# The down projection of a gated MLP: raw float32 strips in two column halves of the array, in place of split strips

## Chip, cores and metric

One Trainium2 chip, all 8 cores, one launch. Every core computes 64 of the 512 tokens on its own; the cores don't talk to each other. The metric is the device time of the slowest core in microseconds, as the median of several executions.

## What is computed

One decoder layer on 512 tokens of width 1024: three kinds of self-attention, cross-attention into 256 memory tokens, and a gated MLP with a short causal convolution, each followed by a layer norm. The part that the change touches is the last one:

```python
u = x @ w_up                                  # 1024 -> 2 x 2816
u = causal_depthwise_conv(u, width=3) + conv_b
g, val = split(u)
y = (gelu(g) * val) @ w_down                  # 2816 -> 1024
x = layer_norm(ALPHA * x + y)
```

## The kernel before, in words

**Weights come as a stream.** All weight matrices are cut into 130 strips of 128 x 1024 float32 (512 KB). SyncE issues their loads in one fixed order, `UNITS`, into 21 buffers (13 of `ring`, 4 of `extra`, later two halves each of `prob_rows` and `forget_rows`). `place_units` decides ahead of time which buffer a strip gets: the one that `released_at` says comes free first. Each load waits until the strip that had the buffer before is done with it (`load`), and SyncE takes the loads strictly in order.

**Two ways to multiply a strip.** A *split* strip is rounded by ScalarE into a high part (`round_strip`, L1150), VectorE subtracts to get the low part (`split_low`, L1476), and TensorE makes three products of one-pass type (fp32r): high x high, high x low, low x high. Its buffer is free once the low part is made. A *native* strip is multiplied as it stands in float32; its buffer is free once TensorE has used it (`direct_used`). `is_native` says which strips are native: of the up strips of a group, quarters 0 and 2. There are eight pairs of buffers for high and low parts (`LATE_PARTS`), so split strip n+8 can be rounded once TensorE is done with split strip n.

**The MLP stage.** `GROUPS` = 11 groups i of 256 hidden columns: four up strips each (`up`, numbers 4i to 4i+3), evacuated by ScalarE (`keep_up`, L1385), turned by TensorE (`turn_up`, L1083), convolved by ScalarE and VectorE (`first_taps` L1394, `convolve` L1831 and L1835), gelu (L1403), product (`gate`, L1843), and then two down strips (`down`) for each group, `DOWN_LAG` = 3 groups later. The stream's order follows: four up strips of group i, then the two down strips of group i-3. TensorE's order in loop i is: up quarters 0 and 1 of group i, `turn_up(i-1)`, quarters 2 and 3, down strips of group i-3. `turn_up(i-1)` waits for `keep_up(i-1)`.

**ScalarE's order** in loop i is written out by hand, and an engine takes its instructions in order: `first_taps(i-1, 0)`, then `round_ahead("up", 4i+1)`, `first_taps(i-1, 1)`, `keep_up(i)`, `round_ahead("up", 4i+3)`, `gelus(i-1)`, and `round_ahead` for the two down strips. `round_ahead` rounds not the strip that it names, but the split strip eight places after it, and waits for that strip's load:

```python
n = SPLIT_OF[UNIT_AT[kind, j]] + LATE_PARTS
if n < N_SPLIT:
    round_strip(n)
```

VectorE has the same order with `split_ahead`. In the MLP stage of before, four strips of each group are split (two up, two down), so eight places are two groups. The first eight split strips of the stage (up strips 1 to 15) are rounded ahead of the loops.

**The down product before.** The gated values are rounded and split too (`gate_high` L1407, `gate_low` L1848) into `gated`, 64 high and 64 low columns for each strip. For strips 0 to 17 one product with 128 columns (high and low values side by side, L1098) and one with 64 (L1104) for each half of 512 output columns; for the last four, three with 64 (L1102, L1104). ScalarE copies the low sums out (L1448), VectorE adds them to the residual (L1892); at the end there is one add and one statistics instruction for each half (L1898, L1899), then the norm.

Of the kernel before, what the change touches and what calls it, by code (L numbers as in the profile page):

```python
# [22 lines left out]
F32 = mybir.dt.float32  # L23
# [6 lines left out]
P = 128  # L30
# [50 lines left out]
WARM_START, WARM_NORMS = 9, (5, 9)  # L81
LOW_TILES = FT - 4
UNITS = [("k", n) for n in range(4)] + [("v", n) for n in range(4)] + [("q", n) for n in range(KT)]
# [18 lines left out]
def is_native(kind, n):  # L102

    return kind == "up" and n % 4 in NATIVE_QUARTERS or kind == "mq" and n in NATIVE_QUERIES

# [177 lines left out]
def build_layer(nc, stream, x_window, x_query, mem_rows, mem_cols, params, tables, last_norm, gate_sums, out):  # L283
# [8 lines left out]
    with ctx:  # L292
# [72 lines left out]

        gated = sb("gated", [P, FT, 2 * OWN], F32R)

# [10 lines left out]
        xp_t = forget_rows[:, MT * MEM_HEADS * NQ:2 * MT * MEM_HEADS * NQ].rearrange("p (m q) -> p m q", m=MT)  # L378
        c1, c2, c3 = 2 * 4 * OWN, 2 * 6 * OWN, 2 * 8 * OWN
        conv = bias_rows[:, 0:c1].rearrange("p (s g q) -> p s g q", s=2, g=4)  # L380
        gelu = bias_rows[:, c1:c2].rearrange("p (s g q) -> p s g q", s=2, g=2)
        gate_out = bias_rows[:, c2:c3].rearrange("p (s g q) -> p s g q", s=2, g=2)
        up_out = tab[:, 0:2, :]

        weighted = gated[:, :, :].rearrange("p f q -> p (f q)")
        weighted_hi = weighted[:, 0:2 * KT * NQ].rearrange("p (k q) -> p k q", k=KT)
# [9 lines left out]
        gain_rows = mem_tok[0:OWN, :, :]  # L396
        down_low = mem_q_flat[0:OWN, 0:D]
        small = den[:, 0:16]
# [105 lines left out]
        gate_made = sem("gate_made")  # L504
        gate_hi_done = sem("gate_hi_done")
        gate_lo_done = sem("gate_lo_done")
        res_turned = sem("res_turned")
        res_evac = sem("res_evac")
        res_made = sem("res_made")
        down_low_out = sem("down_low_out")  # L510
        down_summed = sem("down_summed")
# [135 lines left out]
        def _(pe):  # L647
# [438 lines left out]

            def down(i, halves=(0, 1)):

                n = SPLIT_OF[UNIT_AT["down", i]]
                parts_wait(pe, n)
                pe.wait_ge(gate_lo_done, i // 2 + 1)
                for h in halves:
                    cs = slice(512 * h, 512 * (h + 1))
                    bank = DOWN_BANKS[h]
                    if i < LOW_TILES:
                        pe.matmul(ps[:, bank, :], gated[:, i, :], part(True, n)[:, cs], start=(i == 0), stop=False,  # L1098
                                  skip_group_check=True)
                    else:  # L1100
                        for g in range(2):
                            pe.matmul(ps[0:OWN, bank, :], gated[:, i, g * OWN:(g + 1) * OWN], part(True, n)[:, cs],  # L1102
                                      start=False, stop=False, skip_group_check=True)
                    mm = pe.matmul(ps[0:OWN, bank, :], gated[:, i, 0:OWN], part(False, n)[:, cs], start=False,  # L1104
                                   stop=(i == FT - 1), skip_group_check=True)
                return mm

            for i in range(GROUPS):
                for q in range(4):
                    if q == 0 and i >= 2:  # L1110
                        pe.wait_ge(up_evac, i - 1)
                    if i == 0 and q in NATIVE_QUARTERS:
                        pe.wait_ge(ln_out[1], q + 1)
                    elif i == 0:
                        pe.wait_ge(in_hi_done[1], SPLIT_QUARTERS.index(q) + 1)
                    up(i, q)
                    if q == 1 and i >= 1:
                        turn_up(i - 1)
                if i == 0:

                    for k in range(KT):
                        mm = pe.transpose(ps[0:OWN, RES_BANKS[k // 4], (k % 4) * P:(k % 4 + 1) * P],
                                          x1[:, k, HALO:NQ], ident[:, :])
                    mm.then_inc(res_turned, 1)
                if i >= DOWN_LAG:
                    for j in range(2):
                        down(2 * (i - DOWN_LAG) + j).then_inc(split_used, 1)
            turn_up(GROUPS - 1)
            for i in range(2 * (GROUPS - DOWN_LAG), FT - 2):
                down(i).then_inc(split_used, 1)  # L1130

            for h in range(2):
                down(FT - 2, (h,))
                down(FT - 1, (h,)).then_inc(down_summed, 1)

        @block.scalar
        def _(act):
# [266 lines left out]

            def gate_high(i):
                act.wait_ge(gate_made, i + 1)
                act.activation(gated[:, 2 * i:2 * i + 2, 0:OWN], gate_out[:, i % 2, :, :], ACT.Copy)\  # L1407
                    .then_inc(gate_hi_done, 1)

            def round_ahead(kind, j):  # L1410
# [7 lines left out]
            for i in range(GROUPS):  # L1418
                round_ahead("up", 4 * i)
                if i >= 2:  # L1420
                    gate_high(i - 2)
                if i >= 1:
                    first_taps(i - 1, 0)
                round_ahead("up", 4 * i + 1)
                if i >= 1:
                    first_taps(i - 1, 1)
                round_ahead("up", 4 * i + 2)
                keep_up(i)
                if i == 0:
                    act.wait_ge(res_turned, 1)  # L1430
                    for h in range(2):
                        act.activation(x2_tok[:, 512 * h:512 * (h + 1)], ps[0:OWN, RES_BANKS[h], :], ACT.Copy)\
                            .then_inc(res_evac, 1)
                    act.preload_act_table_set("gelu_apprx_tanh_and_others")
                round_ahead("up", 4 * i + 3)
                if i >= 1:
                    gelus(i - 1)
                if i >= DOWN_LAG:
                    for j in range(2):
                        round_ahead("down", 2 * (i - DOWN_LAG) + j)  # L1440
            gate_high(GROUPS - 2)
            first_taps(GROUPS - 1, 0)
            first_taps(GROUPS - 1, 1)
            gelus(GROUPS - 1)

            act.wait_ge(split_used, SPLIT_OF[UNIT_AT["down", LOW_TILES - 1]] + 1)
            for h in range(2):
                act.activation(down_low[:, 512 * h:512 * (h + 1)], ps[OWN:2 * OWN, DOWN_BANKS[h], :], ACT.Copy)\  # L1448
                    .then_inc(down_low_out, 1)
            gate_high(GROUPS - 1)  # L1450
            act.preload_act_table_set("natural_log_exp_and_others")
            find_rstd(2, OWN)
        @block.vector
        def _(vec):
# [383 lines left out]
            def gate(i):  # L1838
                vec.wait_ge(gelu_done, i + 1)
                vec.wait_ge(value_conv, i + 1)  # L1840
                if i >= 2:
                    vec.wait_ge(gate_hi_done, i - 1)
                vec.tensor_tensor(gate_out[:, i % 2, :, :], gelu[:, i % 2, :, :], conv[:, i % 2, 2:4, :], ALU.mult)\  # L1843
                   .then_inc(gate_made, 1)

            def gate_low(i):
                vec.wait_ge(gate_hi_done, i + 1)
                vec.tensor_tensor(gated[:, 2 * i:2 * i + 2, OWN:], gate_out[:, i % 2, :, :],  # L1848
                                  gated[:, 2 * i:2 * i + 2, 0:OWN].bitcast(F32), ALU.subtract).then_inc(gate_lo_done, 1)

# [14 lines left out]
            for i in range(GROUPS):  # L1865
                split_ahead("up", 4 * i)
                if i >= 2:
                    gate_low(i - 2)
                split_ahead("up", 4 * i + 1)
# [6 lines left out]
                if i >= 1:  # L1876
                    gate(i - 1)
                if i >= DOWN_LAG:
                    split_ahead("down", 2 * (i - DOWN_LAG))
                    split_ahead("down", 2 * (i - DOWN_LAG) + 1)  # L1880
            gate_low(GROUPS - 2)
            gates(GROUPS - 1)
            values(GROUPS - 1)
            gate(GROUPS - 1)
            gate_low(GROUPS - 1)


            vec.wait_ge(res_evac, 2)
            for h in range(2):
                cs = slice(512 * h, 512 * (h + 1))  # L1890
                vec.wait_ge(down_low_out, h + 1)
                vec.scalar_tensor_tensor(x2_tok[:, cs], x2_tok[:, cs], ALPHA, down_low[:, cs], ALU.mult, ALU.add)\  # L1892
                   .then_inc(res_made, 1)
            for h in range(2):
                cs = slice(512 * h, 512 * (h + 1))
                vec.wait_ge(res_made, h + 1)
                vec.wait_ge(down_summed, h + 1)
                chain(vec.tensor_tensor(y_tok[:, cs], x2_tok[:, cs], ps[0:OWN, DOWN_BANKS[h], :], ALU.add))  # L1898
                vec.bn_stats(stats[0:OWN, h, :], y_tok[:, cs]).then_inc(ln_stats[2], 1)  # L1899
# [133 lines left out]
```

## Time and profile before

| | us |
|---|---|
| median of 3 runs | 342.76 (342.67 to 342.96) |
| profiled execution, its own time | 342.79 |
| its span (first to last instruction, slowest core) | 341.0 |
| spans of the eight cores | 339.2 to 341.0 |
| TensorE busy in the span | 324.1 (95%) |
| VectorE, ScalarE busy | 216.9, 183.5 |

The span leaves 1.8 us of the execution's own time outside it. Times within the profile count from the start of the span, on the slowest core. TensorE's busy time is the time in which a matmul is in flight; matmuls overlap, so the distance between the starts of two neighbours says what one costs.

### The profile page before, as it was taken

What the parts mean: (1) busy time and instruction counts of PE and PEld (TensorE: products, weight loads), DVE (VectorE), ACT (ScalarE), POOL (GpSimd) and SP (SyncE); (2) the same over time, 40 slices, a digit from 0 to 9 for tenths busy, and PEclk for the clock granted to TensorE, in tenths of its full rate; (3) what the DMA queues carried; (4) which work ended last, traced back from release to release, by engine and by line L of the source; (5) the groups of instructions that cost most, each with busy time, mean ns of one, the idle gap of its engine ahead of it and who ended that gap; (6) DMA issues with size and microseconds to landing.
All of it is one profiled execution on the core that took longest, in us unless ns stands there. A gap on an engine that the chain in (4) does not pass through costs nothing.

```text
span 341.0 us, 4765 instructions; the slowest of 8 cores (339.2 to 341.0 us)
## 1 busy us (share of the span) xinstructions
PE 324.1 (95%) x1689; PEld 222.2 (65%) x1689; DVE 216.9 (64%) x441; ACT 183.5 (54%) x334; POOL 30.8 (9%) x23
## 2 busy tenths in 40 slices
PE   6799999999999999999899999899999999999991
PEld 5587778666676777656569999776444555555550
DVE  2741342748579357579813448778865788888876
ACT  2743131755355244396215557573677777777770
POOL 0039705080000000000000000000000000000000
PEclk9599999999999999999999999999999999999997
DMA  6999966495100031377999951999999999999001
GB/s 164 322 276 344 331 225 194 138 272 193 57 0 2 0 123 64 123 252 244 278 330 343 329 201 24 315 319 322 333 324 309 338 336 336 346 280 354 13 0 32
DMA packets 21094, 74.90 MB, mean 220 GB/s; under 512 B 2373, under 2 KB 2501, under 8 KB 20685
## 3 DMA queue, kind: packets, MB, share of 16 engines
q1 hardware_dynamic: 20618, 71.43, 65.0%
q10 hardware_dynamic: 453, 3.17, 3.3%
q8 instruction: 13, 0.21, 0.3%
q14 instruction: 10, 0.08, 0.1%
HBM read 74.32 MB, written 0.27 MB: 219 GB/s over the span
## 4 chain that ended last, share of the span: by engine, by line
PE 85%; DVE 7%; issue 2%; DMA 2%; ACT 1%; SPq 0%; DVEq 0%; ACTq 0%
PE ps L678 14%; PE ps L696 12%; PE ps L739 12%; PE ps L1056 11%; PE ps L1072 9%; PE ps L931 4%; PE ps L772 4%; PE ps L991 2%; PE ps L806 2%; PE ps L942 2%; DMA ring<-stream 2%; PE ps L1104 2%; PE ps L1098 2%; PE ps L975 2%; PE ps L787 2%
## 5 line engine op out<-in xcount | busy, mean ns | idle before, releaser
L1150 ACT ACTIVATE w_hi<-ring 128x1024 fp32r<-128x1024 f32 x51 | 52.8, 1054 | 34.7 <-PE ps L678 14.5
L1476 DVE TENSOR_TENSOR w_lo<-ring,w_hi 128x1024 fp32r<-128x1024 f32 x42 | 51.8, 1255 | 12.8 <-ACT w_hi L1150 12.3
L678 PE MATMUL ps<-x_hi,w_hi 128*128 128x512 f32 x64 | 27.1, 423 | 4.1 <-DVE x_lo L1494 4.1
L1227 ACT ACTIVATE prob_rows<-prob_rows,neg_max 66x512 f32<-66x512 f32 x20 | 14.4, 722 | 23.1 <-DVE neg_max L1598 23.1
L1056 PE MATMUL ps<-ring,tab_rows 128*66 128x512 f32 x56 | 26.4, 593 | 0.0
L678 PE MATMUL ps<-x_lo,w_hi 128*128 128x512 f32 x64 | 26.0, 406 | 0.0
L678 PE MATMUL ps<-x_hi,w_lo 128*128 128x512 f32 x64 | 25.9, 405 | 0.0
L696 PE MATMUL ps<-w_hi,x_hi 128*128 128x512 f32 x64 | 25.9, 405 | 0.0
L696 PE MATMUL ps<-w_lo,x_hi 128*128 128x512 f32 x64 | 25.0, 390 | 0.0
L696 PE MATMUL ps<-w_hi,x_lo 128*128 128x512 f32 x64 | 24.9, 390 | 0.0
L617 POOL TENSOR_TENSOR w_lo<-ring,w_hi 128x1024 fp32r<-128x1024 f32 x9 | 21.4, 2403 | 26.8 <-ACT w_hi L1150 26.8
L1527 DVE TENSOR_TENSOR k_lo<-ps,k_hi 128x512 fp32r<-128x512 f32 x8 | 5.5, 692 | 27.5 <-ACT k_hi L1156 27.5
L1598 DVE CUSTOM_DVE_ANT_0 prob_rows<-ps,bias_rows 66x512 f32<-66x512 f32 x20 | 13.4, 683 | 11.6 <-issue 11.3
L1394 ACT ACTIVATE bias_rows<-ps,cols 128x64 f32<-128x64 f32 x44 | 15.3, 404 | 9.3 <-PE ps L1083 9.3
L678 PEld LDWEIGHTS ps<-x_hi,w_hi 128*128 128x128 f32 x64 | 12.7, 198 | 10.9 <-DVE x_lo L1494 4.1
L1476 DVE TENSOR_TENSOR w_lo_more<-ring,w_hi_more 128x1024 fp32r<-128x1024 f32 x14 | 17.0, 1220 | 3.6 <-ACT w_hi_more L1150 3.6
L696 PEld LDWEIGHTS ps<-w_hi,x_hi 128*128 128x128 f32 x64 | 12.0, 188 | 5.3 <-issue 2.9
L1150 ACT ACTIVATE w_hi_more<-ring 128x1024 fp32r<-128x1024 f32 x14 | 14.6, 1047 | 0.0
L678 PEld LDWEIGHTS ps<-x_hi,w_lo 128*128 128x128 f32 x64 | 12.6, 197 | 2.9
L1476 DVE TENSOR_TENSOR w_lo_last<-ring,w_hi_last 128x1024 fp32r<-128x1024 f32 x10 | 12.1, 1221 | 3.4 <-ACT w_hi_last L1150 3.4
L1072 PE MATMUL ps<-w_hi,in_hi 128*66 128x512 f32 x24 | 14.2, 594 | 0.0
L678 PEld LDWEIGHTS ps<-x_lo,w_hi 128*128 128x128 f32 x64 | 12.6, 197 | 2.5
(262 smaller groups left out, 724.3 us busy)
## 6 DMA issues: line engine op xcount, KB each, us to landing
ring<-stream SPq DMA_DIRECT2D x97, 512.0 KB, 13.0
extra<-stream SPq DMA_DIRECT2D x18, 512.0 KB, 13.1
forget_rows<-stream SPq DMA_DIRECT2D x7, 512.0 KB, 13.9
prob_rows<-stream SPq DMA_DIRECT2D x6, 512.0 KB, 14.0
x_raw<-x_window SPq DMA_DIRECT2D x8, 256.0 KB, 7.9
ring<-stream SPq DMA_DIRECT2D x4, 256.0 KB, 7.6
mem_t<-mem_cols ACTq DMA_DIRECT2D x1, 1024.0 KB, 11.9
mem_tok<-mem_rows ACTq DMA_DIRECT2D x1, 1024.0 KB, 16.0
```

The costliest lines, as they stand in the source:

```text
L617: pool.tensor_tensor(part(False, n), slot(u), part(True, n).bitcast(F32), ALU.subtract).then_inc(part_lo_pool, 1)
L678: mm = pe.matmul(ps[:, bank, :], w[:, rows], x[:, k, :], start=(k == 0 and t == 0), stop=(k == KT - 1 and t == 2))
L696: mm = pe.matmul(ps[:, tok, :], x[:, 2 * q + k, ts], w[:, cs], start=(q == 0 and k == 0 and t == 0), stop=(q == 3 and k == 1 and t == 2))
L739: mm = pe.matmul(ps[0:width, banks[h], :], x[:, n, 0:width], w[:, cs], start=(n == 0 and t == 0 and fresh), stop=(n == KT - 1 and t == 2))
L772: mm = pe.matmul(ps[0:NQ, S_BANK[m], :], q[rows, kt, :], k[rows, kt, :], start=(t == 0), stop=(t == 2))
L931: mm = pe.matmul(ps[:, MEMQ_BANKS[j % 2], h * NQ:h * NQ + WIDE], slot(u)[:, c:c + P], act_flat[:, f * NQ:f * NQ + WIDE], start=(k == 0), s ...
L1056: mm = pe.matmul(ps[0:NQ, UP_BANKS[i % 2], :], x1[:, k, 0:NQ], slot(u)[:, cs], start=(k == 0), stop=(k == KT - 1))
L1072: mm = pe.matmul(ps[0:NQ, UP_BANKS[i % 2], :], x[:, k, 0:NQ], w[:, cs], start=(k == 0 and t == 0), stop=(k == KT - 1 and t == 2))
L1150: act.activation(part(True, n), slot(u), ACT.Copy).then_inc(part_hi, 1)
L1227: act.activation(row, row, ACT.Exp, bias=neg_max[:, m:m + 1], scale=-1.0, accum_out=den[:, m:m + 1]).then_inc(exp_done, 1)
L1394: ins = act.activation(conv[:, i % 2, j, :], ps[:, UP_T_BANKS[g][i % 2], j % 2 * NQ + HALO:(j % 2 + 1) * NQ], ACT.Identity, bias=col(COL_C ...
L1476: vec.tensor_tensor(part(False, n), slot(u), part(True, n).bitcast(F32), ALU.subtract)\
```

## The change

Down strips become native: they are neither rounded nor split, and neither are the gated values, which `gate` now writes straight into `gated` as float32. TensorE takes two down strips together (`down_pair`): strip i goes to PSUM partitions 0 to 63 (columns 0 to 63 of the array), strip i+1 to partitions 64 to 127 of the same bank. The two partial sums are added at the end by VectorE, which now has three instructions for each half: residual plus first sum, plus second sum, statistics. `gate_high`, `gate_low` and the copy of low sums go. `LATE_PARTS` stays eight, and `round_ahead` is unchanged. `gated` moves to another place in SBUF.

```diff
-LOW_TILES = FT - 4
 def is_native(kind, n):
-    return kind == "up" and n % 4 in NATIVE_QUARTERS or kind == "mq" and n in NATIVE_QUERIES
+    return kind == "down" or kind == "up" and n % 4 in NATIVE_QUARTERS or kind == "mq" and n in NATIVE_QUERIES
...
-            def down(i, halves=(0, 1)):
...
+            def down_pair(i, h):
+                cs = slice(512 * h, 512 * (h + 1))
+                for j in range(2):
+                    u = UNIT_AT["down", i + j]
+                    if h == 0:
+                        pe.wait_ge(slot_loaded[SLOT[u]], 16 * LOADS[u])
+                        pe.wait_ge(gate_made, i // 2 + 1)
+                    mm = pe.matmul(ps[OWN * j:OWN * (j + 1), DOWN_BANKS[h], :], gated[:, i + j, :], slot(u)[:, cs],
+                                   start=(i == 0), stop=(i == FT - 2), skip_group_check=True)
                 return mm
...
                 if i >= DOWN_LAG:
-                    for j in range(2):
-                        down(2 * (i - DOWN_LAG) + j).then_inc(split_used, 1)
+                    down_pair(2 * (i - DOWN_LAG), 0)
+                    down_pair(2 * (i - DOWN_LAG), 1).then_inc(direct_used, 2)
...
-                if i >= 2:
-                    gate_high(i - 2)
...
-                if i >= DOWN_LAG:
-                    for j in range(2):
-                        round_ahead("down", 2 * (i - DOWN_LAG) + j)
-            gate_high(GROUPS - 2)
...
-            for h in range(2):
-                act.activation(down_low[:, 512 * h:512 * (h + 1)], ps[OWN:2 * OWN, DOWN_BANKS[h], :], ACT.Copy)\
-                    .then_inc(down_low_out, 1)
-            gate_high(GROUPS - 1)
...
-                vec.tensor_tensor(gate_out[:, i % 2, :, :], gelu[:, i % 2, :, :], conv[:, i % 2, 2:4, :], ALU.mult)\
+                vec.tensor_tensor(gated[:, 2 * i:2 * i + 2, :], gelu[:, i % 2, :, :], conv[:, i % 2, 2:4, :], ALU.mult)\
                    .then_inc(gate_made, 1)
...
-                if i >= DOWN_LAG:
-                    split_ahead("down", 2 * (i - DOWN_LAG))
-                    split_ahead("down", 2 * (i - DOWN_LAG) + 1)
...
-                chain(vec.tensor_tensor(y_tok[:, cs], x2_tok[:, cs], ps[0:OWN, DOWN_BANKS[h], :], ALU.add))
+                chain(vec.scalar_tensor_tensor(y_tok[:, cs], x2_tok[:, cs], ALPHA, ps[0:OWN, DOWN_BANKS[h], :], ALU.mult,
+                                               ALU.add))
+                chain(vec.tensor_tensor(y_tok[:, cs], y_tok[:, cs], ps[OWN:2 * OWN, DOWN_BANKS[h], :], ALU.add))
```

## Rows read from the trace of the kernel before

**Rows 1.** The page: busy time by engine; DMA share in 40 slices.
```profile
PE 324.1 (95%) x1689; PEld 222.2 (65%) x1689; DVE 216.9 (64%) x441; ACT 183.5 (54%) x334; POOL 30.8 (9%) x23
...
DMA  6999966495100031377999951999999999999001
```
**Rows 2.** The chain that ended last, 225 to 341: start, us, what.
```profile
262.41 0.25 PE ps L1083 x4
...
295.56 0.24 PE ps L1083 x4
295.81 1.72 PE ps L1056 x4
297.52 1.38 PE ps L1072 x6
...
300.74 1.72 PE ps L1056 x4
```
**Rows 3.** Groups by line and shape, 220 to 341.
```profile
L1056 PE MATMUL ps<-ring,tab_rows 128*66 128x512 f32 x56 | 26.4, 593 | 0.0
L1476 DVE TENSOR_TENSOR w_lo<-ring,w_hi 128x1024 fp32r<-128x1024 f32 x17 | 20.4, 1222 | 4.7 <-ACT w_hi L1150 4.2 <-PE ps L739 0.5
L1150 ACT ACTIVATE w_hi<-ring 128x1024 fp32r<-128x1024 f32 x16 | 16.4, 1048 | 0.0
...
L1098 PE MATMUL ps<-w_hi,gated 128*128 128x512 f32 x16 | 6.3, 392 | 0.0
L1102 PE MATMUL ps<-w_hi,gated 128*64 128x512 f32 x16 | 5.0, 395 | 0.2 <-DVE gated L1848 0.2
```
**Rows 4.** Timeline of TensorE, 74.2 to 75.8.
```profile
74.37 0.39 PE L696 MATMUL ps<-w_hi,x_lo 128*128 128x512 f32 x1
74.69 0.46 PE L772 MATMUL ps<-k_hi,q_hi 32*66 32x512 f32 x2
```
**Rows 5.** Timeline of ScalarE in loop 6, 287 to 292.
```profile
288.21 1.05 ACT L1150 ACTIVATE w_hi<-prob_rows 128x1024 fp32r<-128x1024 f32 x1
289.16 0.70 ACT L1394 ACTIVATE bias_rows<-ps,cols 128x64 f32<-128x64 f32 x2
290.66 0.69 ACT L1385 ACTIVATE tab_rows<-ps,cols 66x512 f32<-66x512 f32 x1 [0.80 <-PE ps L1072]
```
**Rows 6.** Issues of up strips 25, 33 and 41 on SyncE's queue.
```profile
248.93 0.77 SPq L569 DMA_DIRECT2D ring<-stream  x1
266.06 0.50 SPq L569 DMA_DIRECT2D prob_rows<-stream  x1
282.96 0.44 SPq L569 DMA_DIRECT2D extra<-stream  x1
```
**Rows 7.** DMA view, issue to landing: one issue at 197.3, then those three.
```profile
ring<-stream SPq DMA_DIRECT2D x1, 512.0 KB, 4.5
ring<-stream SPq DMA_DIRECT2D x1, 512.0 KB, 14.7
prob_rows<-stream SPq DMA_DIRECT2D x1, 512.0 KB, 17.4
extra<-stream SPq DMA_DIRECT2D x1, 512.0 KB, 19.4
```
**Rows 8.** Busy by stretch: PE, PEld, DVE, ACT, POOL, clock, DMA share, GB/s.
```profile
270.00:285.00 15.00, 15.00 (x61) 7.86 (x59) 11.74 (x27) 11.03 (x20) 0.00 (x0) 1.00 1.01 338
```
**Rows 9.** Timeline of the end, 318 to 341.
```profile
325.44 0.41 PE L1083 MATMUL ps<-ident,tab_rows 66*128 66x66 f32 x4
...
327.14 1.28 ACT L1394 ACTIVATE bias_rows<-ps,cols 128x64 f32<-128x64 f32 x4
...
329.58 0.29 DVE L1843 TENSOR_TENSOR bias_rows<-bias_rows 128x128 f32<-128x128 f32 x1
...
332.01 0.39 PE L1104 MATMUL ps<-w_lo,gated 128*64 128x512 f32 x1
...
332.51 0.68 DVE L1898 TENSOR_TENSOR mem_t<-mem_t,ps 64x512 f32<-64x512 f32 x1 [0.62 <-PE ps L1104]
...
334.61 0.69 DVE L1899 BATCH_NORM_STATS2 den<-mem_t 64x6 f32<-64x512 f32 x1
```

More of the change, by code:

```diff
@@ L364, in build_layer @@
         mem_q = mem_q_flat[:, :].rearrange("p (k q) -> p k q", k=KT)
-        gated = sb("gated", [P, FT, 2 * OWN], F32R)
+        weighted = sb("weighted", [P, 4 * KT * NQ], F32R)
+        gated = mem_q_flat[:, 0:FT * OWN].rearrange("p (f q) -> p f q", f=FT)
         x1 = tab_rows[:, 2 * SEQ:2 * SEQ + KT * NX].rearrange("p (k q) -> p k q", k=KT)
@@ L378, in build_layer @@
         xp_t = forget_rows[:, MT * MEM_HEADS * NQ:2 * MT * MEM_HEADS * NQ].rearrange("p (m q) -> p m q", m=MT)
-        c1, c2, c3 = 2 * 4 * OWN, 2 * 6 * OWN, 2 * 8 * OWN
+        c1, c2 = 2 * 4 * OWN, 2 * 6 * OWN
         conv = bias_rows[:, 0:c1].rearrange("p (s g q) -> p s g q", s=2, g=4)
         gelu = bias_rows[:, c1:c2].rearrange("p (s g q) -> p s g q", s=2, g=2)
-        gate_out = bias_rows[:, c2:c3].rearrange("p (s g q) -> p s g q", s=2, g=2)
         up_out = tab[:, 0:2, :]
-        weighted = gated[:, :, :].rearrange("p f q -> p (f q)")
         weighted_hi = weighted[:, 0:2 * KT * NQ].rearrange("p (k q) -> p k q", k=KT)
@@ L396, in build_layer @@
         gain_rows = mem_tok[0:OWN, :, :]
-        down_low = mem_q_flat[0:OWN, 0:D]
         small = den[:, 0:16]
@@ L504, in build_layer @@
         gate_made = sem("gate_made")
-        gate_hi_done = sem("gate_hi_done")
-        gate_lo_done = sem("gate_lo_done")
         res_turned = sem("res_turned")
         res_evac = sem("res_evac")
-        res_made = sem("res_made")
-        down_low_out = sem("down_low_out")
         down_summed = sem("down_summed")
@@ L1085, in turn_up @@
                 mm.then_inc(up_turned, 1)
-            def down(i, halves=(0, 1)):
[L1091 to L1105, printed above, removed]
+            def down_pair(i, h):
[7 more added lines that the diff above has]
+                                   start=(i == 0), stop=(i == FT - 2), skip_group_check=True)
                 return mm
@@ L1125, in _ @@
                 if i >= DOWN_LAG:
-                    for j in range(2):
-                        down(2 * (i - DOWN_LAG) + j).then_inc(split_used, 1)
+                    down_pair(2 * (i - DOWN_LAG), 0)
+                    down_pair(2 * (i - DOWN_LAG), 1).then_inc(direct_used, 2)
             turn_up(GROUPS - 1)
-            for i in range(2 * (GROUPS - DOWN_LAG), FT - 2):
-                down(i).then_inc(split_used, 1)
+            for i in range(2 * (GROUPS - DOWN_LAG), FT - 2, 2):
+                down_pair(i, 0)
+                down_pair(i, 1).then_inc(direct_used, 2)
             for h in range(2):
-                down(FT - 2, (h,))
-                down(FT - 1, (h,)).then_inc(down_summed, 1)
+                down_pair(FT - 2, h).then_inc(down_summed, 1)
         @block.scalar
@@ L1403, in gelus @@
                 act.activation(gelu[:, i % 2, :, :], conv[:, i % 2, 0:2, :], ACT.Gelu_apprx_tanh).then_inc(gelu_done, 1)
[L1405 to L1408, printed above, removed]
             def round_ahead(kind, j):
@@ L1444, in _ @@
             gelus(GROUPS - 1)
-            act.wait_ge(split_used, SPLIT_OF[UNIT_AT["down", LOW_TILES - 1]] + 1)
-            for h in range(2):
-                act.activation(down_low[:, 512 * h:512 * (h + 1)], ps[OWN:2 * OWN, DOWN_BANKS[h], :], ACT.Copy)\
-                    .then_inc(down_low_out, 1)
-            gate_high(GROUPS - 1)
             act.preload_act_table_set("natural_log_exp_and_others")
@@ L1840, in gate @@
                 vec.wait_ge(value_conv, i + 1)
-                if i >= 2:
-                    vec.wait_ge(gate_hi_done, i - 1)
-                vec.tensor_tensor(gate_out[:, i % 2, :, :], gelu[:, i % 2, :, :], conv[:, i % 2, 2:4, :], ALU.mult)\
+                vec.tensor_tensor(gated[:, 2 * i:2 * i + 2, :], gelu[:, i % 2, :, :], conv[:, i % 2, 2:4, :], ALU.mult)\
                    .then_inc(gate_made, 1)
[L1846 to L1849, printed above, removed]
             def split_ahead(kind, j):
@@ L1866, in _ @@
                 split_ahead("up", 4 * i)
-                if i >= 2:
-                    gate_low(i - 2)
                 split_ahead("up", 4 * i + 1)
@@ L1877, in _ @@
                     gate(i - 1)
-                if i >= DOWN_LAG:
-                    split_ahead("down", 2 * (i - DOWN_LAG))
-                    split_ahead("down", 2 * (i - DOWN_LAG) + 1)
-            gate_low(GROUPS - 2)
             gates(GROUPS - 1)
@@ L1884, in _ @@
             gate(GROUPS - 1)
-            gate_low(GROUPS - 1)
             vec.wait_ge(res_evac, 2)
@@ L1890, in _ @@
                 cs = slice(512 * h, 512 * (h + 1))
[L1891 to L1896, printed above, removed]
                 vec.wait_ge(down_summed, h + 1)
-                chain(vec.tensor_tensor(y_tok[:, cs], x2_tok[:, cs], ps[0:OWN, DOWN_BANKS[h], :], ALU.add))
+                chain(vec.scalar_tensor_tensor(y_tok[:, cs], x2_tok[:, cs], ALPHA, ps[0:OWN, DOWN_BANKS[h], :], ALU.mult,
+                                               ALU.add))
+                chain(vec.tensor_tensor(y_tok[:, cs], y_tok[:, cs], ps[OWN:2 * OWN, DOWN_BANKS[h], :], ALU.add))
                 vec.bn_stats(stats[0:OWN, h, :], y_tok[:, cs]).then_inc(ln_stats[2], 1)
```

## The prediction, on record before the changed kernel ran

> **What bounds the kernel now.** I read the page first: TensorE has a matmul in flight for 95% of the span, and in the tenths the DMA engines are nearly full from the 26th slice of 8.5 us to the 37th [rows 1]. Two engines may bind, so the question is which one ends the waits of the MLP stage. The chain of waits answers it: through the loops it is TensorE alone, one matmul after another [rows 2]. Loop 7 shows a period: quarter 0 and 1, the turn (0.24), quarter 2 (1.72), quarter 3 (1.38 for six one-pass products), the two down strips, next loop. From the end of quarter 3 at 297.52 + 1.38 = 298.90 to 300.74 the down strips take 1.84. A loop is 2 x (1.72 + 1.38) + 0.24 + 1.84 = 8.28.
>
> ScalarE and VectorE are off that chain. What I looked for next is how far they run ahead of the stream of strips. In loop 6 ScalarE rounds up strip 33 at 288.21 [rows 5]. That strip was issued at 266.06 and took 17.4 to land [rows 6, 7]: it had been there since 283.46, 4.75 us before it was wanted. That lead is all. The DMA engines are busy throughout at 338 GB/s [rows 8]. Up strip 25 landed at 248.93 + 14.7 = 263.63 and up strip 41 at 282.96 + 19.4 = 302.36 [rows 6, 7]: 24 strips of the stream in 38.7 us, 1.61 each, so 9.7 for the six of a group, against TensorE's 8.28. The stream is slower than TensorE and lives on what was loaded before.
>
> **TensorE's part of the change.** A float32 quarter is two products in 1.72, four records [rows 2], so a product is 0.86 in two records of 0.43; a one-pass product is 1.38 / 6 = 0.23. A pair of down strips was 8 x 0.23 = 1.84, and 12 x 0.23 = 2.76 for the last two pairs (L1098, L1102 [rows 3] show the shapes). Now it is four float32 products, 64 columns each: 3.44 one after another, 1.72 if the column halves run side by side. No row of before has two column halves next to each other. The nearest row is of row tiles: the score products with 32 rows come as two in 0.46, where one alone is 0.39 [rows 4], so matmuls in different tiles of the array do overlap. The read rate doesn't forbid it either: two float32 records, each 512 columns in 0.43, ask for as many columns per us as one one-pass product in 0.23. I take full overlap. Entering the tiles costs a little: 74.37 to 74.69 is 0.32 where neighbours stand 0.23 apart [rows 4], 0.1 more, and I charge it going in and coming out: 1.92 for a pair. Bounds: 1.72 and, one after another with the switches, 3.6. So a pair costs 0.08 more than before, not less, except for the last two.
>
> The Trainium skill, "TensorEngine Tiling (Array Packing)", Key Properties, says both things: tiles load weights and multiply independently, and changing the tiling mode drains TensorE. The overlap and the 0.1 in [rows 4] agree with it, for row tiles. "TensorE: Matmul & The Clock Gate", Part 3, gives 2.38 times for three column tiles, 0.79 of ideal; as an estimate from that page a pair would be 3.44 / (2 x 0.79) = 2.2 and the sum below 1.8 longer.
>
> **The work that goes.** 22 roundings of 1.05 on ScalarE and 22 subtractions of 1.22 on VectorE [rows 3] go, 23 and 27 us, and the rounding of the gated values. I cost it at nothing: none of it stands on the chain, TensorE's queue covers it. What they do in the freed time is wait, as follows.
>
> **What moves without being edited: the look-ahead.** `round_ahead` names the split strip eight places on. With four split strips a group that was two groups on; with two (the down strips have left the list) it is four. So in loop i ScalarE now waits for up strip 4(i+4)+1, then for 4(i+4)+3. In loop 6 that is up strip 41 instead of 33, and it lands at 302.36 where ScalarE came for its strip at 288.21. ScalarE takes its instructions in order, and behind this wait stand `first_taps(5, 1)`, `keep_up(6)` and the gelu; VectorE stands behind it with `convolve`. TensorE waits for `keep_up(6)` in `turn_up(6)`, which began at 295.56 [rows 2]. Now: 302.36 + 1.05 rounding + 0.70 taps + 0.69 copy [rows 5] + some 0.2 of hand-over = 305.0. That is 9.4 late. The first heavy case is loop 2: up strip 25 at 263.63 makes `keep_up(2)` ready at 266.3, and `turn_up(2)` began at 262.41: 3.9. From there each loop goes at the stream's 9.7, up to loop 6, the last that rounds ahead.
>
> Does the stream keep its pace? It is the same bytes in the same order. Buffers of down strips now come free later, at use; by the rule of `place_units` up 36 now gets the buffer of up 33 and so can go out about 283.46 + 1.05 + 1.22 + 0.2 = 285.9. It is five strips on, due at 283.46 + 5 x 1.61 = 291.5, 5.6 later. A load into a drained queue took 4.5 [rows 7]. So the queue stays fed, with about 1 us to spare. Bounds: at 338 GB/s a strip is 1.55, and up 41 lands 24 x 0.06 = 1.5 earlier; if the queue ran dry by 1 us in three loops, 3 later. The clock is at 1.00, the 2.4 GHz level, in the MLP stage [rows 8]; should the waits lower it in between, a loop of 8.36 in a period of 9.7 has the time.
>
> **The end.** Up to `turn_up(10)`, at 325.44 [rows 9], four more pairs at +0.08: +0.4 (rounded up). From that turn to the first half's sum it was 332.40 - 325.44 = 6.96; now 0.25 and two and a half pairs, 0.25 + 4.8 = 5.05: -1.9. The gate of group 10 doesn't hold it up: from the taps' start to the product's end it was 329.87 - 327.14 = 2.73, about 3.1 after the turn now that no rounding stands ahead of the taps, and the two pairs ahead take 3.84. Then VectorE: from the sum to the second statistics' end it was 335.30 - 332.40 = 2.90. Now two chains of three, 0.70 (taken like L1898) + 0.68 + 0.69 [rows 9], one behind the other: 4.14 + 0.26 of hand-over = 4.4: +1.5. Norm and store stay.
>
> **Sum.** 9.4 + 0.4 - 1.9 + 1.5 = +9.4 us, on the profiled execution's 342.79: 352.2. Its time stands 0.03 above the median of the runs, so the median is forecast at 352.2 too. The likeliest case's own range is 349.4 (pair 1.72, faster stream: 9.4 - 1.5 - 0.4 - 2.4 + 1.5 = +6.6) to 357.5 (pair 2.2 and the queue dry by 3).
>
> **Rivals.**
> 1. *The column halves don't run side by side*: pair 3.6. A loop is then 10.0, above the stream's 9.7, so TensorE binds again after the wait in loop 3: 3.9 + 8 x 1.76 + (0.25 + 9.0 - 6.96) + 1.5 = +21.8: 364.6. For it: no column pair in the trace, and a product of two records could hold the queue. Against it: [rows 4]. 15%.
> 2. *Half overlap*: in program order the two records of one half come before the two of the other; if only the second of one and the first of the next overlap, a half takes 3 x 0.43 and a pair 2.58 + 0.2 = 2.8: 9.4 + 4 x 0.96 + 0.3 + 1.5 = +15.0: 357.8. In [rows 4] the two row tiles start together though a whole chain lies between them in the program, which speaks against it. 10%.
> 3. *Not slower: the strips are there in time.* It needs up strip 41 by about 292.9, so that `keep_up(6)` is done by 295.56: 24 strips in 29.3 us, 1.22 each, 430 GB/s. Then the sum is 8 x 0.08 - 1.9 + 1.5 = +0.2, and with pairs of 1.72 it is -0.9 - 2.4 + 1.5 = -1.8: 341.0. For it: only that fewer strips are held by VectorE; against it 338 GB/s with full engines [rows 8]. 5%.
>
> My forecast: 70%. The range reaches from 348.0 to 364.5: the likeliest case nearly whole, the half overlap, and half of the first rival, about 85% in all. A measurement of this kernel can't tell differences under 0.2%, 0.7 us. Faster by more than that 3%, within it 3%, slower 94%.
>
> **What would show it.** ScalarE's rounding of up strips 25, 29, 33, 37 and 41 is preceded by a wait for the stream's DMA, none before; TensorE idles at `turn_up(2)` to `turn_up(6)` behind `keep_up`, about 4 us first and 1.4 after; from loop 7 on a period of 8.4; records of the two column halves start together; two chains of three instructions on VectorE at the end. I am wrong if ScalarE doesn't wait for DMA in loops 2 to 6, if the last strip lands well before 310, or if a pair takes over 2.3.

## The result and the profile after

The changed kernel takes 352.27 us (median of 4 runs, 351.79 to 353.37) against 342.72 (4 runs, 342.30 to 342.96): a ratio of 1.0279, interval 1.0254 to 1.0304, so 9.55 us slower. The profiled execution took 352.57 with a span of 350.8 on its slowest core, core 4; before it was 342.79, with core 5 the slowest. Rows and times of after are of core 4 unless another core is named. One run in this document, a fifth one of the last experiment (363.40 us, one die at a lower clock), is left out of the numbers.

The page of after: busy time by engine, then the granted clock in tenths of full speed for the 40 slices (8.77 us each), then the shares of the chain.

```profile
PE 327.5 (93%) x1681; PEld 213.7 (61%) x1681; DVE 189.6 (54%) x408; ACT 159.1 (45%) x299; POOL 30.8 (9%) x23
...
PEclk9699999999999999999999999999998998999995
...
PE 70%; DMA 16%; DVE 9%; issue 3%; ACT 2%; SPq 1%; DVEq 0%; ACTq 0%
```

Against [rows 1] VectorE has lost 27 us of work and ScalarE 24, and the kernel is slower. Two new things stand here: DMA has 16% of the chain (2% before), and the granted clock is down to 8 tenths in the 31st and the 34th slice (from 263.1 and from 289.4), in the MLP stage, where it was full before (1.00 from 270 to 285 [rows 8], and also from 255 to 270 and from 285 to 300).

The waits of after from 238 to the end (engine, tile, line, what it waited for: us in total, times, longest).

```profile
ACT w_hi L1137 <- DMA ring<-stream: 9.3, 3, 4.2
...
ACT w_hi_more L1137 <- DMA ring<-stream: 6.1, 2, 4.8
...
PE ps L1076 <- ACT tab_rows L1372: 5.1, 4, 2.5
```

ScalarE's rounding (L1137) waits for the stream; all rows of this kind, eight, make 33.5 us. Before, no such wait stood in this stretch. TensorE pays 5.1 of it, in `turn_up` (L1076), behind `keep_up` (L1372). ScalarE in loop 6 of after answers to [rows 5] (start, duration, operation, in brackets the idle time before it):

```profile
302.23 1.06 ACT L1137 ACTIVATE w_hi_more<-extra 128x1024 fp32r<-128x1024 f32 x1 [4.01 <-DMA extra<-stream]
303.19 0.68 ACT L1381 ACTIVATE bias_rows<-ps,cols 128x64 f32<-128x64 f32 x2
303.77 0.68 ACT L1372 ACTIVATE tab_rows<-ps,cols 66x512 f32<-66x512 f32 x1
```

The same three steps, rounding, taps, copy, began at 288.21 before, and no DMA was waited for. Now they begin 14.0 later, with the landing of up strip 41. The chain of after (start, duration, what) shows how TensorE comes out of the wait and what follows:

```profile
272.42 1.06 ACT w_hi_last L1137
...
282.09 1.07 ACT w_hi L1137
...
294.87 0.46 PE ps L1076 x4
295.33 2.75 PE ps L1049 x4
298.08 2.00 PE ps L1065 x6
...
...
305.21 0.24 PE ps L1076 x4
305.45 1.72 PE ps L1049 x4
307.17 1.40 PE ps L1065 x6
308.56 1.87 PE ps L1091 x8
310.43 1.86 PE ps L1049 x4
...
313.68 0.25 PE ps L1076 x4
...
335.82 0.40 PE ps L1076 x4
336.22 4.47 PE ps L1091 x20
...
344.38 0.70 DVE den L1851
```

Four differences can be read off, and they add up:

- `turn_up(6)`, the row at 305.21, was at 295.56 [rows 2]: **+9.65**.
- From there to `turn_up(10)`: 335.82 − 305.21 = 30.61, before 325.44 − 295.56 = 29.88 [rows 2, 9]: **+0.73**. One loop is 313.68 − 305.21 = 8.47.
- From `turn_up(10)` to the first half's sum: 336.22 + 4.47 − 335.82 = 4.87, before 6.96: **−2.09**.
- From that sum to the end of the second statistics on VectorE, two chains of three: 344.38 + 0.70 − 340.69 = 4.39, before 2.90: **+1.49**.

The sum is +9.78; the two profiled executions differ by 352.57 − 342.79 = 9.78. One of these times, 325.44, is the start of a record in the timeline; the others are starts in the chain, which stand up to 0.17 later. By records alone (`turn_up(6)` at 295.40 and 305.04, `turn_up(10)` at 325.44 and 335.75) the four terms are +9.64, +0.67, −2.02 and +1.49.

### The profile page after: what moved, and what is told of

Its sections match the earlier page's. It is cut to its first block, busy times and chain, and to the rows that moved or that the text cites. A ratio compares the mean times of both kernels' runs of the same rounds, so it can differ in the third digit from the quotient of the medians.

```text
span 350.8 us, 4633 instructions; the slowest of 8 cores (346.0 to 350.8 us)
## 1 busy us (share of the span) xinstructions
PE 327.5 (93%) x1681; PEld 213.7 (61%) x1681; DVE 189.6 (54%) x408; ACT 159.1 (45%) x299; POOL 30.8 (9%) x23
## 4 chain that ended last, share of the span: by engine, by line
PE 70%; DMA 16%; DVE 9%; issue 3%; ACT 2%; SPq 1%; DVEq 0%; ACTq 0%
PE ps L671 14%; PE ps L689 12%; PE ps L732 9%; DMA ring<-stream 8%; PE ps L1049 5%; PE ps L924 4%; PE ps L1091 4%; DMA extra<-stream 4%; PE ps L1065 4%; PE ps L765 3%; DVE w_lo L1447 3%; PE ps L984 2%; PE ps L799 2%; PE ps L935 2%; DMA prob_rows<-stream 2%
## 5 line engine op out<-in xcount | busy, mean ns | idle before, releaser
L1137 ACT ACTIVATE w_hi<-ring 128x1024 fp32r<-128x1024 f32 x44 | 45.6, 1055 | 43.6 <-DMA ring<-stream 15.4
L1447 DVE TENSOR_TENSOR w_lo<-ring,w_hi 128x1024 fp32r<-128x1024 f32 x35 | 43.2, 1255 | 20.8 <-ACT w_hi L1137 20.3
L1049 PE MATMUL ps<-ring,tab_rows 128*66 128x512 f32 x56 | 27.6, 617 | 0.0
L671 PEld LDWEIGHTS ps<-x_hi,w_hi 128*128 128x128 f32 x64 | 12.7, 198 | 10.3 <-issue 3.6
L1802 DVE SCALAR_TENSOR_TENSOR bias_rows<-ps,cols,bias_rows 128x64 f32<-128x64 f32 x44 | 10.3, 276 | 16.0 <-ACT bias_rows L1381 16.0
L1091 PE MATMUL ps<-ring,mem_q_flat 128*64 128x512 f32 x52 | 17.2, 604 | 0.0
L1447 DVE TENSOR_TENSOR w_lo_more<-ring,w_hi_more 128x1024 fp32r<-128x1024 f32 x10 | 12.1, 1221 | 7.7 <-ACT w_hi_more L1137 7.7
L1049 PEld LDWEIGHTS ps<-ring,tab_rows 128*66 128x66 f32 x56 | 6.9, 140 | 12.1 <-issue 11.5
```

The source lines that it names most:

```text
L671: mm = pe.matmul(ps[:, bank, :], w[:, rows], x[:, k, :], start=(k == 0 and t == 0), stop=(k == KT - 1 and t == 2))
L1049: mm = pe.matmul(ps[0:NQ, UP_BANKS[i % 2], :], x1[:, k, 0:NQ], slot(u)[:, cs], start=(k == 0), stop=(k == KT - 1))
L1091: mm = pe.matmul(ps[OWN * j:OWN * (j + 1), DOWN_BANKS[h], :], gated[:, i + j, :], slot(u)[:, cs], start=(i == 0), stop=(i == FT - 2), skip ...
L1137: act.activation(part(True, n), slot(u), ACT.Copy).then_inc(part_hi, 1)
L1447: vec.tensor_tensor(part(False, n), slot(u), part(True, n).bitcast(F32), ALU.subtract)\
```

## Experiments

Each was compared with the kernel before on its chip, in turn with it. The first four shared their runs of before (342.57, 13 runs), the last two theirs (342.95, 8 runs).

**The look-ahead put back.** The change stays; the four steps of look-ahead that it silently added (two groups became four) are taken back.

```diff
+AHEAD = 4
 def released_at(u):
+    if n >= FIRST_UP + LATE_PARTS:
+        return SPLIT_UNITS[n - AHEAD]
 # round_ahead and split_ahead:
-                n = SPLIT_OF[UNIT_AT[kind, j]] + LATE_PARTS
-                if n < N_SPLIT ...
+                n = SPLIT_OF[UNIT_AT[kind, j]] + AHEAD
+                if FIRST_UP + LATE_PARTS <= n < N_SPLIT ...
```

> The changed kernel with the look-ahead of the MLP loops cut from eight split strips to four, so two groups on as before the change; the order of buffers is planned for that. If the time went into ScalarE's wait for strips that have not landed: ScalarE has no wait for DMA in the loops, and what is left is the pair's price and the end, 8 x 0.16 - 1.9 + 1.5 = +0.9 us on the kernel before, about 343.6 (342.5 to 345). If it went into late release of the down strips' buffers or into TensorE's pairs: it stays at 350 or more, and TensorE waits for strips.

Measured: 343.68 (10 runs, 342.58 to 344.87), ratio 1.0026, interval 1.0004 to 1.0048. ScalarE rounds its strips with no idle time before them (its timeline, one of them):

```profile
300.88 1.04 ACT L1140 ACTIVATE w_hi<-extra 128x1024 fp32r<-128x1024 f32 x1
```

And one of its windows (length, TensorE, weight loads, VectorE, ScalarE, GpSimd, granted clock, DMA share, GB/s):

```profile
270.00:285.00 15.00, 15.00 (x61) 6.14 (x59) 6.95 (x20) 7.95 (x16) 0.00 (x0) 1.00 0.98 343
```

TensorE is busy for the whole stretch, the clock full, and the stream runs at 343 GB/s as it did before [rows 8]. So 8.6 of the 9.55 us hang on a constant that the diff doesn't touch. What is left, about 1.1, is the rest of the change: eight loops that are 8.47 − 8.28 = 0.19 longer each, −2.09 and +1.49 at the end, 0.9 in all.

**The wait alone.** The other way round: the kernel before, with nothing of the change but a wait of ScalarE, in loops 2 to 6, for the first of the two up strips that the changed kernel wants there.

```diff
                 if i >= 1:
                     first_taps(i - 1, 0)
+                if 2 <= i <= GROUPS - 5:
+                    u = UNIT_AT["up", 4 * (i + 4) + 1]
+                    act.wait_ge(slot_loaded[SLOT[u]], 16 * LOADS[u])
                 round_ahead("up", 4 * i + 1)
```

> The kernel before, nothing changed but one wait: in loops 2 to 6 ScalarE, ahead of the first rounding of the loop, waits for the load of up strip 4(i+4)+1, the strip that the changed kernel rounds there. Down strips stay split. If that wait is the cause: turn_up(6) is 9.4 us late and nothing gives it back, 342.7 + 9.4 = 352.1 (350.5 to 353.5). If the changed kernel's time comes from its products, buffers or additions: no change, 342.7.

Measured: 351.30 (4 runs, 350.60 to 352.34), ratio 1.0246, interval 1.0201 to 1.0290: 8.7 us for the wait alone, somewhat less than expected, because up strip 41 landed at 300.86 on the profiled core. With the 1.1 of the run above this makes 9.8, against 9.55 for the whole. TensorE's turns in this kernel, on its slowest core (idle time before them in brackets), `turn_up(2)`, (5) and (6):

```profile
264.19 0.47 PE L1083 MATMUL ps<-ident,tab_rows 66*128 66x66 f32 x4 [1.57 <-ACT tab_rows L1385]
...
293.18 0.46 PE L1083 MATMUL ps<-ident,tab_rows 66*128 66x66 f32 x4 [1.14 <-ACT tab_rows L1385]
...
303.15 0.47 PE L1083 MATMUL ps<-ident,tab_rows 66*128 66x66 f32 x4 [1.47 <-ACT tab_rows L1385]
```

At (3) and (4) it waited 1.50 and 0.81. Five loops, five waits, some 9.7 from turn to turn in the mean ((303.15 − 264.19) / 4): the pattern that the prediction gave for the changed kernel. The slowest core of the changed kernel shows another (below).

**Both strips in one column half.** This takes the side by side out of the change and leaves all else. Both strips sum into columns 0 to 63, so the second addition is dropped.

```diff
-                    mm = pe.matmul(ps[OWN * j:OWN * (j + 1), DOWN_BANKS[h], :], ..., start=(i == 0), stop=(i == FT - 2), ...)
+                    mm = pe.matmul(ps[0:OWN, DOWN_BANKS[h], :], ..., start=(i + j == 0), stop=(i + j == FT - 1))
-                chain(vec.tensor_tensor(y_tok[:, cs], y_tok[:, cs], ps[OWN:2 * OWN, DOWN_BANKS[h], :], ALU.add))
```

> The changed kernel with both strips of a pair in columns 0 to 63, one behind the other, and so without the second addition at the end. If the column halves of the changed kernel overlap fully: a pair is 3.5 to 3.6 us here, a loop 10.0, above the stream's 9.7, and TensorE binds: 3.9 + 8 x 1.76 + 2.3 + 0.1 = +20.4 on the kernel before, about 363 (360 to 365). If the halves give nothing, or the stream hides the products: no longer than the changed kernel, 352.

Measured: 363.79 (4 runs, 362.29 to 365.55), ratio 1.0609, interval 1.0557 to 1.0662. Its chain:

```profile
309.74 3.58 PE ps L1091 x8
...
344.27 10.46 PE ps L1091 x24
```

A pair takes 3.58 where the changed kernel takes 1.87: 1.91 times for two halves. The float32 quarter behind it takes 1.86 in both kernels. The first rival forecast what this kernel does, and not what the changed one does. In the changed kernel the records show the overlap directly (timeline of TensorE in loop 7):

```profile
316.95 0.64 PE L1091 MATMUL ps<-extra,mem_q_flat 128*64 128x512 f32 x1
316.96 0.64 PE L1091 MATMUL ps<-ring,mem_q_flat 128*64 128x512 f32 x1
317.43 0.59 PE L1091 MATMUL ps<-extra,mem_q_flat 128*64 128x512 f32 x1
317.44 0.59 PE L1091 MATMUL ps<-ring,mem_q_flat 128*64 128x512 f32 x1
```

The strip in `extra` and the strip in `ring` go to different halves and start 0.01 apart. The Trainium skill, "TensorEngine Tiling (Array Packing)", Key Properties, says that tiles load and multiply independently; these rows show the multiplying side by side for column halves.

**Half the bytes of a down strip.** If the stream's bytes set the landing of up strip 41, fewer bytes bring it earlier. Only the left 512 columns of each down strip are loaded, and they serve for both halves, so the right half of the down product is another one than the reference's.

```diff
+                if UNITS[u][0] == "down":
+                    sp.dma_start(slot(u)[:, 0:half], stream[u, :, 0:half]).then_inc(slot_loaded[SLOT[u]], 16)
+                    return
-                    mm = pe.matmul(..., gated[:, i + j, :], slot(u)[:, cs], ...)
+                    mm = pe.matmul(..., gated[:, i + j, :], slot(u)[:, 0:512], ...)
```

> The changed kernel with only the first 512 columns of each down strip loaded and used for both halves of the output (so the right half of the down product is wrong); all instructions but the loads stay, the look-ahead too. The stream is then 5 strips' worth a group, 8.0 us. If the landing of the strips sets the time: up strip 41 lands 14 x 0.8 = 11 us earlier, at 291, and 343.7 (342.5 to 345.5) is left. If the order of ScalarE's work or its amount sets it, whatever lands when: 352.

Measured: 346.96 (4 runs, 345.69 to 348.81), ratio 1.0121, interval 1.0070 to 1.0172. That missed: on the slowest core, core 7, up strip 41 landed at 296.87, 5.4 earlier than on the slowest core of the changed kernel, and the time fell by 5.3, but the strip was expected at 291. One thing holds: landing and time move about one for one. On cores 0, 3 and 4 the expectation came true: ScalarE began to round up strip 41 at 291.90, 291.96 and 291.52, and TensorE waited at no turn of loops 2 to 6. ScalarE on core 4:

```profile
291.52 1.06 ACT L1140 ACTIVATE w_hi_more<-extra 128x1024 fp32r<-128x1024 f32 x1 [4.29 <-DMA extra<-stream]
```

The time is that of the slowest core, and its chain says why the landing moved too little there:

```profile
268.34 1.07 ACT w_hi_last L1140
...
269.43 1.24 DVE w_lo_last L1450
...
270.69 0.33 SPq L565
...
271.06 7.51 DMA prob_rows<-stream
...
278.60 1.07 ACT w_hi L1140
...
287.89 1.07 ACT w_hi L1140
```

and its window from 270 to 285 shows a stream with room left (on the other cores the DMA share in this window was 0.84 to 0.99):

```profile
270.00:285.00 15.00, 12.81 (x50) 5.19 (x52) 7.72 (x22) 6.47 (x13) 0.00 (x0) 1.00 0.72 216
```

Follow one lap: an up strip has landed, ScalarE rounds it (1.07), VectorE subtracts (1.24), and its buffer is free. SyncE was held up at that buffer; it issues the load into it (0.33) and, right behind it, the load into another buffer that ScalarE is already waiting for, which lands 6.2 to 7.5 later. Each lap serves one group: 268.34 to 278.60 to 287.89 to 296.87, 9.5 in the mean, though the DMA engines are only 72% busy in the window. So on this core, with a sixth of the bytes gone, the lap through the buffers set the pace. On core 4 the same three laps took (291.52 − 265.14) / 3 = 8.8 in the mean; why the cores differ is not shown. In the changed kernel the lap stands in the chain from 272.42 to 282.09 and to the landing at 292.60, and ScalarE's row at 302.23 ends the next: 9.9 in the mean, with a DMA share of 0.98 to 1.00 beside it; a group's bytes take 9.7 there by the prediction's count. Which of the two holds it in the changed kernel, bytes or lap, no run here separates.

**A version worth keeping: all up quarters split.** The old look-ahead of eight is right when a group has four split strips. So the down strips stay raw and the two up quarters that were multiplied in float32 are split in their place, from group 1 on: a quarter is then 1.39 instead of 1.72, and eight strips are two groups again.

```diff
-    return kind == "down" or kind == "up" and n % 4 in NATIVE_QUARTERS or kind == "mq" and n in NATIVE_QUERIES
+    return kind == "down" or kind == "up" and n in NATIVE_QUARTERS or kind == "mq" and n in NATIVE_QUERIES
...
 # ScalarE and VectorE also round and subtract the inputs of pairs 0 and 2
+            round_pair(1, 0)
+            round_pair(1, 2)
...
+            low_pair(1, 0)
+            low_pair(1, 2)
```

> The changed kernel with all up quarters split from group 1 on (group 0 keeps its two native ones), down strips native in column pairs. Four split strips a group again, so eight places are two groups, and ScalarE and VectorE do the work that the down strips no longer ask of them. If the look-ahead in groups is what the change lost, and a native quarter costs TensorE 1.72 to 1.86 where a split one costs 1.39: no waits up to loop 6, a loop of 4 x 1.39 + 0.25 + 1.95 = 7.8 against 8.28 before, 8 x 0.5 + 2 x 0.7 = 5.4 less, the end -0.4: about 337 (335.5 to 339.5). If the stream at 9.7 a group binds even so: 341 or more, with waits of ScalarE for DMA in loops 7 and 8 that reach TensorE.

Measured: 336.83 (5 runs, 336.71 to 337.47), ratio 0.9822, interval 0.9794 to 0.9849. It beats both kernels. Its chain and one of its windows:

```profile
307.15 0.25 PE ps L1080 x4
307.40 2.78 PE ps L1069 x12
310.18 1.87 PE ps L1095 x8
312.05 2.93 PE ps L1069 x12
314.97 0.25 PE ps L1080 x4
...
320.26 4.47 PE ps L1095 x20
```

```profile
270.00:300.00 30.00, 30.00 (x140) 15.02 (x139) 26.03 (x53) 22.55 (x40) 0.00 (x0) 1.00 1.01 339
```

A loop is 7.82, against 8.28 before and 8.47 after, TensorE alone is on the chain, ScalarE waits for no load, and the stream keeps 339 GB/s. VectorE is busy for 26.03 of 30 us: the time that the change had freed there is spent again, where TensorE gains by it.

**The last two pairs half by half.** On top of that version the last two pairs are done for the left 512 columns first, so that VectorE's end starts while TensorE does the right ones.

```diff
-            for i in range(2 * (GROUPS - DOWN_LAG), FT - 2, 2):
+            for i in range(2 * (GROUPS - DOWN_LAG), FT - 4, 2):
 ...
             for h in range(2):
+                mm = down_pair(FT - 4, h)
+                if h == 1:
+                    mm.then_inc(direct_used, 2)
                 down_pair(FT - 2, h).then_inc(down_summed, 1)
```

> As e4_split_ups, and the last two pairs go half by half: the left 512 columns of both, then the right 512 of both, so that VectorE can sum the left half while TensorE makes the right. The left sum is done 0.9 us earlier, less what the gate of the last group then holds up (0.3): 0.6 us less than e4_split_ups, about 336.4. If VectorE's two chains of three at the end are hidden or the gate holds TensorE longer: the same as e4_split_ups.

Measured: 336.25, 336.40, 336.69 and 337.31, ratio 0.9809, interval 0.9781 to 0.9838. The expected 0.6 isn't there, and whether anything is can't be told from these runs: they lie across those of the version above. The profile has 0.28: from the turn to the first sum 324.26 − 319.68 = 4.58 instead of 4.86. Its timeline shows what took the rest (a record of the pair before, then the first two of the last pair):

```profile
322.20 0.59 PE L1095 MATMUL ps<-forget_rows,mem_q_flat 128*64 128x512 f32 x1
...
323.08 0.61 PE L1095 MATMUL ps<-prob_rows,mem_q_flat 128*64 128x512 f32 x1 [0.28 <-DVE mem_q_flat L1823]
323.20 0.61 PE L1095 MATMUL ps<-ring,mem_q_flat 128*64 128x512 f32 x1
```

The last pair now comes before its gated values are made: TensorE idles 0.28 behind VectorE. Within a pair products start 0.43 apart, so the last pair could have begun at 322.20 + 0.43 = 322.63 and begins 0.45 later, where the expectation had 0.3; and its halves start 0.12 apart instead of 0.01. The cover for that gate was the order that was taken away.

## Why the prediction came out as it did

**Look-ahead, +9.4: the mechanism and the size held, the path inside only in part.** The landing of up strip 41 was forecast for 302.36 and ScalarE began to round it at 302.23; `turn_up(6)` was forecast for 305.0 and stands at 305.21 in the chain. That it came so close is partly luck: over the eight cores of this execution the rounding of up strip 41 begins between 297.93 and 302.23, and it is the slowest core that ends the time. The kernel with the wait alone and the one with the look-ahead put back show that this step carries nearly all of the time. But the prediction had TensorE wait at each of `turn_up(2)` to `turn_up(6)`, about 4 us first, then 1.4, the last one for up strip 41. On cores 2, 3, 5, 6 and 7 it did wait at all five, 1.02 to 2.60 first and then 0.60 to 2.11: there the pattern held, and the first wait was forecast too long. On core 4, the slowest, it waited longest at `turn_up(2)` and `turn_up(5)`:

```profile
265.15 0.70 PE L1076 MATMUL ps<-ident,tab_rows 66*128 66x66 f32 x4 [2.48 <-ACT tab_rows L1372]
...
294.87 0.46 PE L1076 MATMUL ps<-ident,tab_rows 66*128 66x66 f32 x4 [1.83 <-ACT tab_rows L1372]
```

Beside these it waited 0.35 at (1) and 0.42 at (4), and not at all at (3) and (6). The first wait is short because up strip 25, forecast for 263.63, was being rounded at 262.88; `turn_up(2)` was 265.15 − 262.41 = 2.74 late and not 3.9, and the four loops behind it took 9.97 each in the mean instead of 9.7, which made up for it. The waits are missing because of the step on the clock: "should the waits lower it in between, a loop of 8.36 in a period of 9.7 has the time". After the two longest waits the windows show this:

```profile
266.00:268.00 2.00, 2.00 (x3) 0.47 (x2) 1.64 (x5) 1.84 (x4) 0.00 (x0) 0.50 0.92 328
...
296.00:298.00 2.00, 2.00 (x4) 0.59 (x3) 0.99 (x4) 1.62 (x4) 0.00 (x0) 0.50 1.02 344
298.00:300.00 2.00, 2.00 (x7) 0.90 (x5) 0.89 (x2) 0.22 (x1) 0.00 (x0) 0.68 1.05 352
```

The granted clock was 0.50, the level of 1.2 GHz, for some microseconds, and the quarters after `turn_up(5)` took 2.75 and 2.00 instead of 1.72 and 1.39: 1.6 longer. With that the loop was 305.21 − 294.87 = 10.3, longer than the stream's 9.7. The copy of `keep_up(6)` was done at 303.77 + 0.68 = 304.45; TensorE, slowed, came for it 0.6 later. So the last wait that sets the end is that at `turn_up(5)`, for up strip 37, and after it the slow clock. The step failed by 0.6 us in place and hardly in size, because what the stall at (6) would have cost the slow loop cost instead. On the slowest core of the kernel with the wait alone no wait is over 1.6, and TensorE is at full clock: there the path is as forecast, with a wait in every loop. The length of the wait doesn't settle it: on core 6 of the changed kernel the longest one, 2.60, left the granted clock at 1.00.

```profile
263.53 0.46 PE L1076 MATMUL ps<-ident,tab_rows 66*128 66x66 f32 x4 [2.60 <-ACT tab_rows L1372]
...
264.00:266.00 2.00, 2.00 (x6) 0.69 (x5) 1.50 (x7) 1.47 (x4) 0.00 (x0) 1.00 0.87 324
```

**The pair, 1.92: mis-sized by 0.09.** It measured 1.87, and the float32 quarter behind it takes 1.86 instead of 1.72, so 2.01. The charge going out is 0.14, paid by the next quarter and not by the pair; it stands behind the pairs in one column half too, so it is not the price of running two halves at once. Four loops cost 0.67 to 0.73 more instead of 0.4. Rule and trace on the speed side by side: the Trainium skill, "TensorE: Matmul & The Clock Gate", Part 3, has 2.38 times for three column tiles, from which an estimate for two was 1.6 times in the prediction; the rows have 3.58 against 1.87, 1.91 times, and the measurement decides. The rivals with pairs of 2.8 and 3.6 are both excluded by this duration and by the starts 0.01 apart.

**The work that goes, nothing.** It held, from both sides: with the look-ahead put back, 24 and 27 us less work on ScalarE and VectorE brought no time, since TensorE bounded the loop.

**The stream keeps its pace with about 1 us to spare.** The windows of after have the DMA engines at 0.98 to 1.00, so the queue was fed: the 24 strips from up strip 25 to 41 took 302.23 − 262.88 = 39.35, 1.64 each against the forecast 1.61. But the margin was not seen for what it is: the landing lies on a closed lap of landing, rounding, subtraction, issue and load, of 9.9, next to the bytes' 9.7. With half the bytes of a down strip the strips were there in time, as the third rival had it, on three of the eight cores; on the slowest the lap kept them late.

**The end: −1.9 and +1.5.** Measured −2.09 (−2.02 by records) and +1.49. The gated values were there in time, as costed; the half-by-half version shows how close that was.

**The total, +9.4.** The terms miss by +0.25, +0.33, −0.19 and −0.01, +0.38 together, so the profiled execution is at 352.57 and not at 352.2; that the median lies within 0.1 of the forecast is luck in the last digits. The upper end of the likeliest case was added up wrongly: with a pair of 2.2 and the queue dry by 3 the prediction's terms give 14.1, so 356.9 and not 357.5.

## What to carry to other kernels

A look-ahead counted in items of a list grows in time when items leave the list: whenever a change takes steps out of a schedule, reread every "n places on" in it, and compute for the farthest one when its data lands. Work freed on an engine off the critical path is worth nothing until something on the path takes it, as the split up quarters do. A stall of two microseconds on TensorE can cost more than itself, because the clock may come back lower, so look at the granted clock behind each new wait. Look at every core, too: the slowest one is not the typical one here, and an experiment can come out as expected on three cores and miss on the one that is timed.

## What the runs showed of the hardware

- Two float32 products in the two column halves of the array run side by side almost in full, each with its own weights and its own moving rows: 1.87 us for four products, 3.58 in one half. In either case the float32 quarter (two products) behind them takes 1.86 instead of 1.72.
- The granted clock fell to 0.50 behind waits of 2.48 and 1.83 us on TensorE (core 4), and stayed at 1.00 behind one of 2.60 on core 6 of the same execution; it also stayed at 1.00 behind five waits of 0.81 to 1.57 on core 4 of the kernel with the wait alone, in all windows from 255 to 300.
- A load of 512 KB took 6.2 to 7.5 us to land in the kernel with fewer bytes (core 7, DMA share 0.72 from 270 to 285 and 0.94 from 285 to 300); the shortest landing shown before is 4.5 [rows 7].
